# Softmax division moved from the probabilities to the attention output, which is now made with queries on the partitions

### What is the reference?

```python
for start in range(0, S, Q_BLOCK):          # S = 512, Q_BLOCK = 128
    end = start + Q_BLOCK
    s = (einsum("bqhd,bkhd->bhqk", q_nope[:, start:end], k_nope[:, :end])
         + einsum("bqhd,bkd->bhqk", q_pe[:, start:end], k_pe[:, :end]))
    s = s.astype(float32) * scale
    p = softmax(where(causal, s, NEG_INF), axis=-1)
    outs.append(einsum("bhqk,bkhd->bqhd", p, v[:, :end]))
...
merged = sigmoid(gate_a) * y_rnn + sigmoid(gate_b) * y_mla
return merged @ w_out
```

### What does the change do?

The exponentials are transposed undivided. `weigh` now runs once per head, with the transposed probabilities as the stationary operand and the values as the moving one (64 columns), ten matmuls per head, so that queries lie on the partitions of the result. VectorE multiplies that result (128 x 256) with the reciprocal sums on its way from PSUM into `osb`. For each pair `turn_out` transposes four 128x128 blocks of `osb`, which gives channels on the partitions again; it runs after the next pair's second scores. `pt` has one buffer in place of two, the banks and the order of the transposes change, and on VectorE `take` is joined to `merge`, and the second query rotation stands before the scaling.

```diff
-        pt = at("pt", 166, [P, 2, 10 * P])
+        pt = at("pt", 186, [P, 10 * P])
+        osb = at("osb", 192, [P, 4, P])
...
-                        pe.wait_ge(sem["pn_ready"], at("pn_ready", h + 1))
+                        pe.wait_ge(sem["p_ready"], at("p_ready", 4 * h + 4))
                         if h:
-                            pe.wait_ge(sem["pt_ready"], at("pt_ready", 3 * h))
+                            pe.wait_ge(sem["o_ready"], at("o_ready", h))
...
-                    def weigh(p):
-
-                        pe.wait_ge(sem["pt_ready"], at("pt_ready", 6 * p + 6))
-                        for j in range(4):
-                            for i in range(2):
-                                h = 2 * p + i
-                                mm = nc.tensor.matmul(ps[64 * i:64 * i + 64, 5, j * P:S], vals[:, j, h * VH:h * VH + VH],
-                                                      pt[:, i, PT_KEYS[j]:PT_KEYS[j] + (4 - j) * P], start=(j == 0), stop=(j == 3),
-                                                      skip_group_check=True)
+                    def weigh(h):
+
+                        pe.wait_ge(sem["pt_ready"], at("pt_ready", 3 * h + 3))
+                        for b in range(4):
+                            for j in range(b + 1):
+                                mm = nc.tensor.matmul(ps[:, 3, b * VH:b * VH + VH], pt[:, PT_OFF[b] + j * P:PT_OFF[b] + j * P + P],
+                                                      vals[:, j, h * VH:h * VH + VH], start=(j == 0), stop=(j == b))
+                        mm.then_inc(sem["o_mm"], 1)
+
+                    def turn_out(p):
+
+                        pe.wait_ge(sem["o_ready"], at("o_ready", 2 * p + 2))
+                        for b in range(4):
+                            mm = nc.tensor.transpose(ps[:, 5, b * P:b * P + P], osb[:, b, :], ident)
                         mm.then_inc(sem["y_mm"], 1)
...
                             scores(h + 1)
+                            turn_out(p - 1)
                             if more:
                                 project_early(p)
...
                             half_gate(ps[:, 6, :], gate_unit(p, 0), 1)
+                        weigh(h)
...
-                        weigh(p)
+                        weigh(h + 1)
+                    turn_out(PAIRS - 1)
...
-                    def normalise_rows(h):
+                    def sum_recip(h):
                         c = h % 4 * 4
                         dve.wait_ge(sem["p_ready"], at("p_ready", 4 * h + 4))
                         step.step(dve, V.reciprocal(small[:, 3, c:c + 4], small[:, 2, c:c + 4]))
-                        for b in ORDER:
-                            rows = pb[:, h % 2, PB_AT[b]:PB_AT[b] + (b + 1) * P]
-                            ins = V.tensor_scalar(rows, rows, small[:, 3, c + b:c + b + 1], None, ALU.mult)
-                        ins.then_inc(sem["pn_ready"], 1)
+
+                    def normalise_out(h):
+                        c = h % 4 * 4
+                        dve.wait_ge(sem["o_mm"], at("o_mm", h + 1))
+                        V.tensor_tensor(osb[:, :, h % 2 * VH:h % 2 * VH + VH],
+                                        ps[:, 3, 0:4 * VH].rearrange("p (b e) -> p b e", b=4),
+                                        small[:, 3, c:c + 4].unsqueeze(2).to_broadcast([P, 4, VH]), ALU.mult
+                                        ).then_inc(sem["o_ready"], 1)
...
-                        if p:
-                            take(p - 1)
-                        else:
-                            normalise_rows(0)
                         row_max(h + 1)
+                        sum_recip(h)
                         if p:
                             merge(p - 1)
                         if more:
                             rotate_q(h + 2, 6)
-                        normalise_rows(h + 1)
+                            rotate_q(h + 3, 7)
+                        normalise_out(h)
                         if more:
-                            rotate_q(h + 3, 7)
                             row_max(h + 2)
-                            normalise_rows(h + 2)
+                        sum_recip(h + 1)
+                        normalise_out(h + 1)
                         merge_rnn(p)
-                    take(PAIRS - 1)
                     merge(PAIRS - 1)
```

More of the change, by code:

```diff
@@ L75 @@
         "k_ready": PAIRS, "s_mm": 4 * HEADS, "nmax_ready": 4 * HEADS, "p_ready": 4 * HEADS, "t_mm": 3 * HEADS,
-        "pt_ready": 3 * HEADS, "pn_ready": HEADS, "y_mm": PAIRS, "y_taken": PAIRS, "merged": PAIRS,
+        "pt_ready": 3 * HEADS, "o_mm": HEADS, "o_ready": HEADS, "y_mm": PAIRS, "y_taken": PAIRS, "merged": PAIRS,
         "gb_sig": PAIRS, "ga_sig": PAIRS, "ff_tap": 2 * FC, "ff_conv": FC, "ff_gelu": FC, "ff_done": FC}
@@ L642, in first_block @@
                  "v_mm", "v_ready", "q_mm", "k_mm", "qn_ready", "qr_ready", "k_ready", "s_mm", "nmax_ready", "p_ready",
-                 "t_mm", "pt_ready", "pn_ready", "y_mm", "y_taken", "merged", "gb_sig", "ga_sig",
+                 "t_mm", "pt_ready", "o_mm", "o_ready", "y_mm", "y_taken", "merged", "gb_sig", "ga_sig",
                  "ff_tap", "ff_conv", "ff_gelu", "ff_done", "bias_mm"])
@@ L658, in first_block @@
         SCORE_BANK, SCORE_AT = (0, 0, 1, 2), (0, P, 0, 0)
-        PB_AT = (7 * P, 8 * P, 4 * P, 0)
-        PT_KEYS = (0, 4 * P, 7 * P, 9 * P)
-        PT_DONE = ((4, 0, 4, (0,)), (3, 4, 3, (1,)), (5, 7, 3, (2, 3)))
+        PT_BANK, PT_AT = (3, 3, 5, 4), (0, P, 0, 0)
+        PB_AT, PT_OFF = (7 * P, 8 * P, 4 * P, 0), (0, P, 7 * P, 3 * P)
+        PT_DONE = ((3, 0, 3), (4, 3, 4), (5, 7, 3))
         ORDER = (3, 2, 0, 1)
@@ L886, in turn @@
                     def turn(h):
-                        pe.wait_ge(sem["pn_ready"], at("pn_ready", h + 1))
+                        pe.wait_ge(sem["p_ready"], at("p_ready", 4 * h + 4))
                         if h:
-                            pe.wait_ge(sem["pt_ready"], at("pt_ready", 3 * h))
+                            pe.wait_ge(sem["o_ready"], at("o_ready", h))
                         else:
                             pe.wait_ge(sem["g_ready"], at("g_ready", C8))
-                        for bank, first, _, keys in PT_DONE:
+                        for bank, blocks in ((3, (0, 1)), (4, (3,)), (5, (2,))):
@@ L894, in turn @@
                             if bank == 5 and h >= 2 and h % 2 == 0:
                                 pe.wait_ge(sem["y_taken"], at("y_taken", h // 2))
[L896 to L899, removed]
+                            for b in blocks:
+                                for j in range(b + 1):
+                                    mm = nc.tensor.transpose(ps[:, bank, PT_AT[b] + j * P:PT_AT[b] + j * P + P],
+                                                             pb[:, h % 2, PB_AT[b] + j * P:PB_AT[b] + j * P + P], ident)
@@ L1116, in evac_pt @@
                     def evac_pt(h):
-                        for i, (bank, first, n, _) in enumerate(PT_DONE):
+                        for i, (bank, first, n) in enumerate(PT_DONE):
                             act.wait_ge(sem["t_mm"], at("t_mm", 3 * h + i + 1))
-                            nc.scalar.activation(pt[:, h % 2, first * P:(first + n) * P], ps[:, bank, 0:n * P], ACT.Copy
+                            nc.scalar.activation(pt[:, first * P:(first + n) * P], ps[:, bank, 0:n * P], ACT.Copy
                                                  ).then_inc(sem["pt_ready"], 1)
@@ L1358, in merge_rnn, with merge @@
                         step.step(dve, V.scalar_tensor_tensor(tmp[:, 0, :], tga[:, :], 1.0, gate_r[:, p, :], ALU.add, ALU.mult))
-                    def take(p):
+                    def merge(p):
                         dve.wait_ge(sem["y_mm"], at("y_mm", p + 1))
@@ L1364, in take @@
                         V.scalar_tensor_tensor(tmp[:, 1, :], tb[:, :], 1.0, ps[:, 5, :], ALU.add, ALU.mult).then_inc(sem["y_taken"], 1)
-                    def merge(p):
                         dve.wait_ge(sem["y_taken"], at("y_taken", p + 1))
```

### What does the profiler show before the change?

The page is one execution under the profiler, slowest core; times in us unless marked ns, Lnnn a source line. Parts: engine busy times, 40 slices in busy tenths (PEclk is TensorE's granted clock), DMA queues, the critical chain, the costliest instruction groups (busy, mean ns, idle before and its releaser), DMA issues. The chain is left out here.

```text
span 2960.1 us, 35519 instructions
## 1 busy us (share of the span) xinstructions
PE 2813.3 (95%) x12486; PEld 2195.4 (74%) x12486; DVE 1810.2 (61%) x2544; ACT 1099.0 (37%) x1899; POOL 1541.8 (52%) x929
## 2 busy tenths in 40 slices
PE   8999999999999999999999899999999799899996
PEld 6777778888877777778888767777776567687674
DVE  6787754443147877554431377676776585867775
ACT  3534333221035334232220234524655335434553
POOL 4544476666764534666666654664234344672241
PEclk9999999999999999999999899999999899999998
DMA  4222222333332221223333221135991321246942
GB/s 153 73 69 64 63 81 84 94 99 94 99 93 71 72 64 58 79 79 99 95 97 104 79 81 57 51 97 223 350 362 38 132 72 50 73 173 254 362 151 86
DMA packets 87033, 338.25 MB, mean 114 GB/s; under 512 B 19952, under 2 KB 22768, under 8 KB 77936
## 3 DMA queue, kind: packets, MB, share of 16 engines
q1 hardware_dynamic: 67744, 303.33, 31.2%
q0 software_dynamic: 17280, 26.26, 2.5%
q10 hardware_dynamic: 1872, 6.82, 0.6%
HBM read 371.98 MB, written 30.41 MB: 136 GB/s over the span
## 5 line engine op out<-in xcount | busy, mean ns | idle before, releaser
L179 POOL TENSOR_SCALAR wh<-ring 128x1024 fp32r<-128x1024 f32 x335 | 369.3, 1102 | 944.3 <-PE ps L240 742.7
L181 POOL TENSOR_TENSOR wl<-ring,wh 128x1024 fp32r<-128x1024 f32 x335 | 827.5, 2470 | 28.0
L238 PE MATMUL ps<-xh,wh 128*128 128x512 f32 x1720 | 696.3, 405 | 30.7 <-DVE xl L1191 11.8
L239 PE MATMUL ps<-xl,wh 128*128 128x512 f32 x1720 | 675.8, 393 | 0.0
L240 PE MATMUL ps<-xh,wl 128*128 128x512 f32 x1720 | 675.5, 393 | 0.0
L238 PEld LDWEIGHTS ps<-xh,wh 128*128 128x128 f32 x1720 | 327.2, 190 | 113.3 <-issue 30.8
L239 PEld LDWEIGHTS ps<-xl,wh 128*128 128x128 f32 x1720 | 327.2, 190 | 71.7 <-issue 6.3
L240 PEld LDWEIGHTS ps<-xh,wl 128*128 128x128 f32 x1720 | 326.3, 190 | 70.1
L1427 DVE SCALAR_TENSOR_TENSOR taps<-ps,par,taps 128x511 f32<-128x511 f32 x192 | 143.8, 749 | 237.3 <-ACT taps L1165 222.4
L2850 DVE TENSOR_TENSOR ew_l<-ew,ew_h 128x1024 fp32r<-128x1024 f32 x184 | 213.0, 1216 | 0.0
L2421 ACT ACTIVATE ew_h<-ew 128x1024 fp32r<-128x1024 f32 x184 | 179.2, 1050 | 0.0
(11 more groups left out here) (523 smaller groups left out, 5239.3 us busy)
## 6 DMA issues: line engine op xcount, KB each, us to landing
ring<-in_w SPq DMA_DIRECT2D x343, 512.0 KB, 3.6
ew<-in_eu SPq DMA_DIRECT2D x32, 2048.0 KB, 9.8
ew<-in_ed SPq DMA_DIRECT2D x32, 1024.0 KB, 9.5
yg<-ypicks SPq DMA_DIRECT2D x16, 512.0 KB, 7.3
xrows<-xr ACTq DMA_DIRECT2D x8, 512.0 KB, 2.6
z<-in_x SPq DMA_DIRECT2D x4, 512.0 KB, 4.4
gw<-in_gw SPq DMA_DIRECT2D x2, 1024.0 KB, 6.1
out<-z SPq DMA_DIRECT2D x8, 256.0 KB, 2.9
```

The source lines that it names most:

```text
L179: nc.gpsimd.tensor_scalar(hi, raw, 1.0, 0.0, ALU.mult, ALU.add).then_inc(sem["w_hi"], 1)
L181: nc.gpsimd.tensor_tensor(lo, raw, hi, ALU.subtract).then_inc(sem["w_split"], 1)
L238: nc.tensor.matmul(out, wh, xh, start=first, stop=False, **kw)
L239: nc.tensor.matmul(out, wh, xl, start=False, stop=False, **kw)
```

### How fast was the old version?

| what | value |
|---|---|
| time, median of 3 runs | 2961.85 us (2961.43 to 2965.39) |
| the profiled execution: its time, its span | 2961.85 us, 2960.1 us |
| mean granted TensorE clock | 0.967 |
| TensorE busy with matmuls | 2813.3 us (95%) |
| TensorE busy with weight loads | 2195.4 us (74%) |
| VectorE busy | 1810.2 us (61%) |
| ScalarE busy | 1099.0 us (37%) |
| GpSimd busy | 1541.8 us (52%) |

### What did the forecast say?

TensorE was taken to bound the head loop. Sixteen pairs growing by 2.65 us each add 42 us, less 5 us of saved waits, plus 2 at the layers' ends: about 39 us more, 3000 us, range 2984 to 3011.

### What happened to the run time?

New time over old: 1.0139, so slower.

The changed kernel takes 3001.8 us (3000.6 to 3003.3, four runs) against 2961.64 us before (four runs): slower by 1.4%, ratio 1.0139, 95% interval 1.0128 to 1.0151. Over 31 executions of the changed kernel the median was 3004.5 us (2997.5 to 3008.3). The profiled execution after has a span of 3001.2 us, the one before of 2960.1.

A forecast was written before the change was run, and what follows sets the result against it.

The forecast's parts named there:

- two terms that were about right: On TensorE, a pair's new weighing takes 4.5 us against 2.4 before, and its four added output transposes about 0.45 us.
- one whose sign was wrong: TensorE's waits on the scaled probabilities and the keys were to shrink, 5 us saved in all.
- the weighing: Twenty passes per head on TensorE at 0.112 us each: 2.2 us a head, 4.5 a pair.
- the transposes: Four transposes of the output added per pair on TensorE, about 0.45 us.
- the layers' ends: Product, scaling and transposes stand in series at the end of each layer, perhaps 1 us each; 2 us in the sum.
- The step that failed: Row maxima start some 1.3 us sooner in the first pair, the keys follow; 5 us of TensorE's waits saved in all.
- The case in which passes of 64 columns cost half as much: TensorE passes at half of 0.112 us: pairs grow 6 us in all, about 2959 us; faster 0.03, within 0.2% 0.04.

### Why was the prediction right, and where a step of it failed?

The forecast of 3000 us (2984 to 3011) holds the measured 3001.8 us, by two terms that were about right and one whose sign was wrong. That it came within 2 us is partly luck. The forecast was 39 us more, all of it in the two attention loops (in each layer the stretch from the second scores of the first pair to the first product with `merged_h`). These grew by 44.0 us: the waits came out 8.4 us worse than forecast, the weighing, the transposes and the layers' ends 3.9 us better. The rest of the program, whose instructions are unchanged, was 2.9 us shorter in the profiled execution.

- **Main cause, as forecast: weight loads.** The changed product makes each 128x128 block of probabilities the stationary operand and streams only 64 value columns past it. A pass costs 109 ns on the mean of a head, forecast as 112 from products with a single moving column in another part of the program. With 128 moving columns it cost 111 ns; with 64 weight columns in place of 128 it cost 65 ns. Inside a head the passes start 112 ns apart with 64 or 128 moving columns, and 58 ns apart with half the weight columns. The weights' columns set it. With the weights halved and one wait removed as well (the merge of the recurrent branch put ahead of the scaling on VectorE), the two loops fell from 452.5 to 422.6 us; they had 408.5 before the change. Twenty passes are 2.18 us a head and 4.36 a pair (forecast 4.5), where the old product took 2.39 for both heads. That is 31.5 of the 44 us that the loops grew. The granted clock was 1.00 of full speed in a steady pair before and after, so it has no part in the pair's growth. The Trainium skill, in "TensorE: Matmul & The Clock Gate", section "LDWEIGHTS (loading the stationary operand)", lets a load's time go by the columns of the stationary operand, columns / 1.2 in ns, 107 for 128 and 53 for 64; the spacings of 112 and 58 ns lie 5 ns above it at both.
- **Why the old product was cheap.** It ran 16 passes over 5120 columns in 2.30 us, 0.45 ns a column, while the scores take 2.07 us for 2560, 0.81 ns a column. Its two heads, each with 64 weight columns and its own half of the output partitions, ran side by side: in the trace before, their passes start two by two, 7 ns apart, and the next two come 0.43 us later at 512 columns, the time that one such pass of the scores takes. The new passes start one by one. That the 128 weight columns alone end the pairing was not tried by itself.
- **Transposes of the output.** Four transposes a pair bring channels back onto the partitions: forecast 0.45 us a pair, measured 0.35, with 0.15 of handover before them and 0.59 us of waiting at a layer's end.
- **The step that failed: waits given back.** I expected 5 us back, since VectorE no longer scales the probabilities and the row maxima, and with them the next pair's keys, would come sooner. In the first pair of each layer they did (1.39 us each, 2.8 in all; forecast 1.3). In the steady pairs the opposite happened: the wait for the keys rose from 0.20 to 0.48 us and a wait of 0.23 us for the rotated query appeared, 6.2 us in all over 12 pairs. TensorE's waits in the loops thus rose by 3.4 us where they were to shrink by 5.
- **Why those waits grew.** VectorE scales the second head's output after its weighing, and the merge of the recurrent branch, which used to run during the weighing, now stands behind that. The row maxima start 2.24 us after the scores in place of 1.17. VectorE's timeline, first before (scores at 236.02), then after (scores at 212.23):
```profile
234.46 1.12 DVE L1358 SCALAR_TENSOR_TENSOR tmp<-tga,gate_r 128x512 f32<-128x512 f32 x1 [2.79 <-ACT tga L1146]
...
237.19 0.30 DVE L1335 TENSOR_TENSOR ps<-ps,cst 128x128 f32<-128x128 f32 x1 [0.30 <-PE ps L883]
```
```profile
212.50 0.42 DVE L1362 TENSOR_TENSOR osb<-ps,small 128x256 f32<-128x256 f32 x1 [9.76 <-PE ps L908]
212.84 1.60 DVE L1371 SCALAR_TENSOR_TENSOR tmp<-tga,gate_r 128x512 f32<-128x512 f32 x1
214.47 0.30 DVE L1344 TENSOR_TENSOR ps<-ps,cst 128x128 f32<-128x128 f32 x1
```
With the merge put first again, the steady wait was 0.20 us and the loops 7.0 us shorter. The kernel then took 2994.8 us, ratio to before 1.0114 (1.0097 to 1.0131).
- **What the removed scaling was worth.** With the scaling left out of the old kernel, a steady pair kept its 25.93 us and the loops lost 2.9 us. The median of the kernel as a whole fell by 8.6 us, and where the part beyond the loops went stays open. VectorE was off the path in the steady pairs, so taking 1.27 us a head from it bought almost nothing.
- **A sum of the forecast that is off.** The case in which passes of 64 columns cost half as much was put at 2959 us. By the forecast's own terms, 6 us more, 5 back and 2 at the layers' ends, it comes to about 2965. The passes did not cost half, so the case did not arise.

### What carries over to other kernels?

Before swapping the operands of a product, count weight loads as well as columns: here a pass of f32 with 128 weight columns took 112 ns from start to start with 64 and with 128 moving columns alike, and 58 ns with 64 weight columns, and two products that had run side by side on 64 weight columns each no longer did. Work taken from an engine with slack is worth only the waits that it ends; look for who waits in the steady part, not for busy time. When an operation that waits for a late result is put into an engine's fixed order, what stands behind it becomes late too, and the critical engine's savings can vanish in that wait: halving the weights' columns brought 12.9 us in the loops with that wait and 22.9 without it.

### What did the runs show of the hardware that was not expected?

The same VectorE operation (merge of the recurrent branch, two operands in SBUF, 128x512) took 1.60, 2.48 or 1.06 us by where it fell beside GpSimd's work on the weights (in all 16 pairs of the changed kernel 1.59 to 1.60). Timelines of GpSimd and VectorE, first the changed kernel:
```profile
211.55 2.35 POOL L181 TENSOR_TENSOR wl<-ring,wh 128x1024 fp32r<-128x1024 f32 x1
...
212.84 1.60 DVE L1371 SCALAR_TENSOR_TENSOR tmp<-tga,gate_r 128x512 f32<-128x512 f32 x1
```
with half the weight columns:
```profile
212.24 2.36 POOL L181 TENSOR_TENSOR wl<-ring,wh 128x1024 fp32r<-128x1024 f32 x1
...
212.67 2.48 DVE L1371 SCALAR_TENSOR_TENSOR tmp<-tga,gate_r 128x512 f32<-128x512 f32 x1
```
and with the merge first:
```profile
211.58 1.05 POOL L179 TENSOR_SCALAR wh<-ring 128x1024 fp32r<-128x1024 f32 x1 [3.04 <-PE ps L240]
...
212.11 1.06 DVE L1371 SCALAR_TENSOR_TENSOR tmp<-tga,gate_r 128x512 f32<-128x512 f32 x1 [8.20 <-issue]
```
GpSimd's operations end at 213.90, 214.60 and 212.63, VectorE's at 214.44, 215.15 and 213.17: 0.54 to 0.55 us later each time, whatever the start. The VectorE operation began inside the GpSimd one and, to judge by these ends, did its work only when that was over. A rotation of the queries in the changed kernel does the same: 2.77 us in place of 0.68, ending at 226.67, 0.54 us after GpSimd's operation. The Trainium skill, in "SBUF — State Buffer", section "SBUF: two separate sides", says that the two engines hold a common pair of SBUF ports exclusively for a whole instruction, and that a VectorE operation with two SBUF inputs is blocked by a GpSimd one that reads SBUF; the rows agree. It would also explain how halving the weights lengthened the wait for the keys: the merge then started 0.43 us after GpSimd's operation of 2.36 us and not 1.29 us after it, and grew from 1.60 to 2.48 us, 0.88 more, with the wait for the keys in a steady pair going from 0.48 to 1.16 us. That this blocking alone made it so was not tried by itself.
